# Dividing the attention probabilities ahead of their turn, with the values as the stationary operand

**Profiler page.** How to read it: one execution, slowest core, us unless ns; L and a number is a source line. 1 busy time by engine, 2 the same in 40 slices (tenths; PEclk the granted TensorE clock), 3 DMA queues, 4 the chain that set the end, 5 groups by cost and what they waited for, 6 DMA issues and landing times.

```text
span 2762.6 us, 34390 instructions
## 1 busy us (share of the span) xinstructions
PE 2719.8 (98%) x13798; PEld 2155.7 (78%) x13798; DVE 1147.8 (42%) x1897; ACT 999.2 (36%) x1565; POOL 1212.7 (44%) x601
## 2 busy tenths in 40 slices
PE   7999999999999999999999999999999999999999
PEld 4578888888778776788876778777888887777887
DVE  3257343137540325322114577654224445666311
ACT  4343422342242324332223213565222335666311
POOL 1236035225603541355433345676555555545443
PEclk9999999999999999999999999999999999999999
DMA  9853343125592325044332333324443333222433
GB/s 370 314 170 107 107 123 90 46 90 198 172 118 69 87 66 153 25 118 120 104 89 69 104 87 81 107 69 138 126 118 99 92 92 107 77 77 77 149 114 88
DMA packets 450317, 318.20 MB, mean 115 GB/s; under 512 B 32336, under 2 KB 404816, under 8 KB 447344
## 3 DMA queue, kind: packets, MB, share of 16 engines
q1 hardware_dynamic: 418112, 280.03, 34.6%
q10 hardware_dynamic: 32048, 35.98, 5.6%
HBM read 299.08 MB, written 28.95 MB: 119 GB/s over the span
## 4 chain that ended last, share of the span: by engine, by line
PE 94%; POOL 2%; DVE 1%; issue 1%; ACT 1%; SPq 1%; DMA 1%; DVEq 0%; ACTq 0%; POOLq 0%
PE acc L2044 81%; PE aux L2044 7%; PE ssq L2047 3%; PE ssq L2044 2%; POOL w_lo L1246 1%; PE aux L2047 1%; DMA ada_ring<-in_w_ada 1%; DVE rstd L1544 0%; POOL staged_lo L1263 0%; SPq L711 0%; ACT p_t L1069 0%; DVE p L1654 0%; ACT w_hi L950 0%; DVE gate_rows L1622 0%; POOL sq_sum L1402 0%
## 5 line engine op out<-in xcount | busy, mean ns | idle before, releaser
L1246 POOL TENSOR_TENSOR w_lo<-raw,w_hi 128x1024 fp32r<-128x1024 f32 x362 | 878.1, 2426 | 1290.9 <-ACT w_hi L950 1290.9
L2044 PE MATMUL acc<-h_hi,w_hi 128*128 128x512 f32 (+1 forms) x3232 | 1194.4, 386 | 7.6 <-POOL w_lo L1246 2.8
L2044 PE MATMUL acc<-h_hi,w_lo 128*128 128x512 f32 (+1 forms) x3232 | 1172.4, 380 | 0.0
L2044 PE MATMUL acc<-h_lo,w_hi 128*128 128x512 f32 (+1 forms) x2464 | 872.1, 376 | 0.0
L950 ACT ACTIVATE w_hi<-raw 128x1024 fp32r<-128x1024 f32 x362 | 383.5, 1060 | 1029.8 <-PE acc L2044 1012.6
L2044 PEld LDWEIGHTS acc<-h_hi,w_hi 128*128 128x128 f32 x3232 | 584.6, 188 | 162.6 <-issue 46.1
L2044 PEld LDWEIGHTS acc<-h_hi,w_lo 128*128 128x128 f32 x3232 | 584.1, 188 | 118.7
L2044 PEld LDWEIGHTS acc<-h_lo,w_hi 128*128 128x128 f32 x2464 | 440.2, 188 | 84.5 <-issue 4.1
L2044 PE MATMUL acc<-out_t_lo,w_hi 128*128 128x512 f32 x768 | 299.0, 389 | 0.0
L1544 DVE RECIPROCAL rstd<-rstd 128x512 f32<-128x512 f32 (+1 forms) x29 | 118.0, 4071 | 266.6 <-ACT rstd L998 266.5
L2044 PEld LDWEIGHTS acc<-out_t_lo,w_hi 128*128 128x128 f32 x768 | 144.4, 188 | 28.9
(11 more groups left out here) (258 smaller groups left out, 2482.2 us busy)
## 6 DMA issues: line engine op xcount, KB each, us to landing
raw<-in_w_in SPq DMA_DIRECT2D x52, 1024.0 KB, 6.0
raw<-in_even_w_in SPq DMA_DIRECT2D x41, 1024.0 KB, 5.6
raw<-in_odd_w_in SPq DMA_DIRECT2D x36, 1024.0 KB, 5.6
ada_ring<-in_w_ada SPq DMA_DIRECT2D x32, 1024.0 KB, 6.0
gate_ring<-in_w_ada SPq DMA_DIRECT2D x16, 1024.0 KB, 7.2
raw<-in_w_out SPq DMA_DIRECT2D x16, 1024.0 KB, 5.9
raw<-in_even_w_out SPq DMA_DIRECT2D x16, 1024.0 KB, 5.9
raw<-in_odd_w_out SPq DMA_DIRECT2D x16, 1024.0 KB, 6.7
```

Source lines behind the costliest of these rows:

```text
L1246: G_.tensor_tensor(WL[half][:], RAW[G.rs][:, half * HALF * P:(half + 1) * HALF * P], WH[half][:].bitcast(F32), ALU.subtract).then_inc(S["l ...
L2044: return M.matmul(out_, lhsT, rhs, start=start, stop=stop, skip_group_check=True)
```

**Timings so far.**

| what | value |
|---|---|
| median of 3 runs | 2760.3 us (2757.96 to 2761.34) |
| profiled execution, its own time | 2764.39 us |
| its span | 2762.6 us |
| TensorE matmul busy | 2719.8 us, 98% of the span |
| VectorE / ScalarE / GpSimd busy | 1147.8 / 999.2 / 1212.7 us |
| chain that ended last | TensorE 94% |
| 770 to 812 us (mixer c): TensorE, VectorE, ScalarE busy | 39.08, 26.87, 22.80 of 42 us |
| 535 to 600 us (mixer b): TensorE, VectorE, ScalarE busy | 62.94, 32.29, 32.47 of 65 us |
| 1757 to 1763 us (sparse attention's first units): granted TensorE clock | 0.72 |

**Task.**

```python
s = einsum('bqhgd,bkhd->bhgqk', q, k) * scale    # b: + bias, masked; c: masked to a window, with a sink
p = softmax_with_sink(s, sink)                   # exp(s - max) / (sum [+ exp(sink - max)])
o = einsum('bhgqk,bkhd->bqhgd', p, v) * silu(g)  # a, b, d: 768 keys; c: 512 or 640 keys
```

**Patch.** The probabilities are multiplied by the reciprocal of their row sum in place, on VectorE, before TensorE turns them (`even`). In the output matmul the values become the stationary operand and the turned probabilities move, so that the output arrives turned; `ON`, `out_turn` and `finish_turns` go away, the outputs of alternate units take two places in `AUX`, and the gate multiplication reads them there. VectorE's and ScalarE's orders within a unit change. In the sparse attention VectorE runs the first of a group's middle units (the second unit of all) before the previous group's norm work, and GpSimd waits for a count of norms ahead of one of its picks.

```diff
 # ScalarE
                 for n in range(16):
+                    if n < 15:
+                        exp(n + 1)
                     act.wait_ge(S["t_ready"], u + 1)
                     need(act, "o_ready", u - 1)
                     A.activation(PTS[u % 2][:, 0:nk], SSQ[:, 0:nk], ACT.Copy).then_inc(S["pt_ready"], 1)
-                    if n < 15:
-                        exp(n + 1)
 # VectorE
+                def even(n):
+                    u = U0 + n
+                    c, p = u % 8, PB[u % 2][:, 0:keys(m, n % 4)]
+                    dve.wait_ge(S["p_ready"], u + 1)
+                    if m == "c":
+                        L.link(Vv.tensor_tensor(SM[:, c:c + 1], SM[:, c:c + 1], ES[:, c:c + 1], ALU.add))
+                    L.link(Vv.reciprocal(RI[:, c:c + 1], SM[:, c:c + 1]))
+                    Vv.tensor_scalar(p, p, RI[:, c:c + 1], None, ALU.mult).then_inc(S["p_even"], 1)
                 def finish(n):
-                    dve.wait_ge(S["turned"], u + 1)
+                    dve.wait_ge(S["o_ready"], u + 1)
...
-                    Vv.tensor_tensor(o, AUX[:, 512:512 + P], g, ALU.mult).then_inc(S["out_done"], 1)
+                    at_ = 512 * (n % 2)
+                    Vv.tensor_tensor(o, AUX[:, at_:at_ + P], g, ALU.mult).then_inc(S["out_done"], 1)
                 maxima(0)
                 side(item["last"][1])
                 gates()
+                even(0)
+                maxima(1)
                 for n in range(16):
                     if n < 15:
-                        maxima(n + 1)
-                    if n:
-                        finish(n - 1)
...
-                    Vv.tensor_scalar(ON[u % 2][:], AUX[:, 0:P], RI[:, c:c + 1], None, ALU.mult)\
-                      .then_inc(S["on_ready"], 1)
-                finish(15)
+                        even(n + 1)
+                    if n < 14:
+                        maxima(n + 2)
+                    finish(n)
 # VectorE, sparse attention
-                    if scores_first:
-                        after(prev)
-                    for _, name, s in middle:
+                    for n, (_, name, s) in enumerate(middle):
                         unit[name](s)
+                        if scores_first and n == 0:
+                            after(prev)
 # GpSimd, sparse attention
+                if s == 3:
+                    pool.wait_ge(S["normed"], 9)
 # TensorE
-                    pe.wait_ge(S["p_ready"], u + 1)
+                    pe.wait_ge(S["p_even"], u + 1)
...
-                    if n:
-                        out_turn(n - 1)
                     pe.wait_ge(S["pt_ready"], u + 1)
-                    need(pe, "on_ready", u)
+                    need(pe, "out_done", u - 1)
...
-                        e = mm(AUX[:, 0:P], PTS[u % 2][:, b * P:(b + 1) * P],
-                               vv[:, tile * width + kv * P:tile * width + (kv + 1) * P], b == 0, b == nb - 1)
+                        e = mm(AUX[:, 512 * (n % 2):512 * (n % 2) + P],
+                               vv[:, tile * width + kv * P:tile * width + (kv + 1) * P],
+                               PTS[u % 2][:, b * P:(b + 1) * P], b == 0, b == nb - 1)
                     e.then_inc(S["o_ready"], 1)
-                held.append(out_turn)
```

More of the change, by code:

```diff
@@ L459, in build @@
     PTS = [at(f"p_t{s}", TOK, (186 + 3 * s) * K1) for s in range(2)]
-    ON = [at(f"o_nat{s}", P, 192 * K1 + 512 * s) for s in range(2)]
     GROW = at("gate_rows", D, 180 * K1)
@@ L546, in build @@
             "copied", "fp32_done", "pad_clear", "pad_done", "dve_link", "pool_link",
-            "s_ready", "neg_ready", "p_ready", "t_ready", "pt_ready", "o_ready", "on_ready", "turned", "out_done",
+            "s_ready", "neg_ready", "p_ready", "t_ready", "pt_ready", "o_ready", "p_even", "out_done",
             "bias_ready", "o_hi", "o_lo", "od_hi", "od_lo",
@@ L1042, in exp @@
                         h = n // 4
-                        need(act, "on_ready", u - 7)
+                        need(act, "p_even", u - 7)
                         e = A.activation(ES[:, c:c + 1], NG[:, c:c + 1], ACT.Exp,
@@ L1714, in attend @@
                 gates()
+                even(0)
+                maxima(1)
                 for n in range(16):
-                    u = U0 + n
-                    c = u % 8
                     if n < 15:
-                        maxima(n + 1)
-                    if n:
-                        finish(n - 1)
-                    if m == "d" and n > 4 and n % 4 == 2:
-                        own_lo(n // 4 - 1)
[L1724 to L1729, removed]
-                    Vv.tensor_scalar(ON[u % 2][:], AUX[:, 0:P], RI[:, c:c + 1], None, ALU.mult)\
-                      .then_inc(S["on_ready"], 1)
-                finish(15)
+                        even(n + 1)
+                    if n < 14:
+                        maxima(n + 2)
+                    finish(n)
+                    if m == "d" and n > 4 and n % 4 == 1:
+                        own_lo(n // 4 - 1)
                 if m == "d":
@@ L2176, in second @@
                     need(pe, "aux_free", G.aux)
+                    need(pe, "out_done", FIRST_U["d"])
                     src, swap = {"qn": lambda: (ktile(QR, G.j // 2, SEQ), SWAP_D),
@@ L2217, in step @@
                                            k == 0 and m == 0, k == KT - 1 and m == 2)
-                            if half == 0 and k8 == 1:
-                                finish_turns()
                             if half == 0 and k8 == at_first:
@@ L2239, in _ @@
             step.eng = pe
-            held = []
             def flush(prev, prev2):
@@ L2246, in flush @@
                     second(prev)
-            def finish_turns():
-                while held:
-                    held.pop()(15)
             def attend(item):
@@ L2283, in scores @@
                     e.then_inc(S["s_ready"], 1)
[L2285 to L2289, removed]
                 release(pe, last[0].emptied)
@@ L2481, in x_turn @@
                     pe.wait_ge(S[f"xl{G.j // 4}"], 64)
+                    need(pe, "out_done", FIRST_U["d"] + 16)
                     need(pe, "x_here", G.j - 1)
@@ L2517, in late @@
                             e.then_inc(S["half_done"], 1)
-                        if k == 1:
-                            finish_turns()
                         if k == at_first and prev is not None:
```

**Effect.** New time over old: 1.0026, so close to no change.

The changed kernel takes 2767.92 us (median of 7 runs, 2766.18 to 2769.7) against 2760.3 us (2757.04 to 2761.91): ratio 1.0026, 95% interval 1.0017 to 1.0036. It is 7.6 us slower. Its profiled execution took 2768.26 us by its own time, with a span of 2766.5 us.

The account below looks back on a forecast made before the run. The prediction took TensorE, busy 98% of the span, to bound the kernel. Attentions about 11 us slower, less 5 us from the sparse attention, gave +6 us, 2766 us, range 2754 to 2776.

Parts of the forecast that it names:

- slower by over 0.2%: Whole kernel: the outcome class given the largest chance, 0.45, against 0.36 for within 0.2% and 0.19 for faster.
- The missing turn: Four mixers' attentions: dropping the 128x128 output's turn from TensorE saves 0.11 us a unit, at most 7 us over 64.
- Mixer c loses about 7 us to a loop through VectorE and ScalarE: Mixer c: maxima, exponentials and division without overlap make a unit about 3.3 us instead of 2.87; about 7 us lost.
- Mixer b loses about 2 us: Mixer b, masked too: its VectorE and ScalarE loop is about as long as its TensorE work; about 2 us lost.
- Mixers a and d keep TensorE as their bound: Mixers a and d: TensorE stays the bound, so each gains about 1.5 us.
- The four starts: Start of each attention: first division and second unit's exponentials stand in the way, about 1.3 us each, 5 in all.
- The sparse attention's reordering: Sparse attention: second unit's maxima precede a 3.35 us reciprocal, removing TensorE's 3.46 us wait; 4.5 to 5 us back.
- The strongest way to the other side: All four mixers: divisions fit VectorE's idle time, keeping 7 us of turns and 5 of the wait; 2748 us.

**Why the prediction was right: the loop was there, the sparse attention gave half.**

The prediction was 2766 us with a range of 2754 to 2776, and "slower by over 0.2%" had the largest chance, 0.45; 2767.92 was measured, 7.6 us or 0.28% slower.

**The main cause.** The division of the probabilities ahead of their turn costs more than the turn of the output that it saves. Taking the division out of the changed kernel brought it from 2767.92 to 2758.65 us, and shortened mixer c alone by 6.65 us. ScalarE's new order (exponentials of the next unit ahead of the copy of this one) has a smaller cost when there is no division: putting that order back too brought the time to 2754.42 us, 5.9 us under the kernel before. With the division in place the new order is a gain: putting back that order alone gave 2777.48 us. In c the maxima, the exponentials, the division and the next maxima follow one another on VectorE and ScalarE with no overlap; a unit of 640 keys takes 3.38 us where it took 2.87. The division was taken out whole, so these numbers price its work and its place together.

- *The missing turn gives 0.11 us a unit.* Right: units in a went from 3.397 to 3.285 us and in d from 4.687 to 4.575. With the division left out and ScalarE's order put back the attentions together were 8.8 us shorter, more than the 7 us forecast, because c went from 2.858 to 2.583 us a unit; VectorE's work and order in c changed as well there, and no run says which of the two gave the rest. The swapped operands of the output matmul cost nothing that the traces show: the same count, the same median of 275 ns in a, c and d.
- *Mixer c loses about 7 us to a loop through VectorE and ScalarE, its start not counted.* The loop is right, and so is its length (3.3 us forecast, 3.38 measured for 640 keys). The size is too large: c got 6.25 us longer, but 0.8 of that is its start, which the sum held apart, so the units lost 5.4. Half of them have 512 keys and a loop of 3.07 us.
- *Mixer b loses about 2 us because it has such a loop too, its start not counted.* The step that failed. b got 2.5 us longer, but 2.1 of that is its start; its units went from 3.397 to 3.400 us and lost 0.4 together, nearly all in the last one. What holds them there is not the division either: with it left out they stayed at 3.40 us. They are bound by ScalarE's new order: the copy of a unit waits behind the next unit's exponentials, and a loop over two units of 6.8 us goes through TensorE. With the old order and no division b ran at 3.285.
- *Mixers a and d keep TensorE as their bound and gain about 1.5 us each.* Right: without the starts they gained 1.45 each.
- *The four starts cost about 5 us, for the first division and for the second unit's exponentials.* Right in both causes, and 6.4 us: the first turn comes later by 0.92, 0.92, 0.28 and 1.88 us in a, b, c and d, and the second unit's turn by another 0.63, 1.18, 0.52 and 0.02. With the division left out the first turns of a, b and d came as early as before, and the second ones of a, b and c still came late. About 1 us of d's 1.88 is something the prediction did not have, a division stretched beside GpSimd's work (last section). In a and d the starts ate the whole gain of the units (lengths +0.10 and +0.45). The timeline at the start of b shows both waits, the first line from the kernel before and the others from the changed one:

```profile
539.46 0.87 PE L2047 MATMUL ssq<-ident_sb,p 128*128 128x128 f32 x6 [0.62 <-ACT p L1039]
...
541.27 0.62 DVE L1707 TENSOR_SCALAR p<-p,row_inv 128x768 f32<-128x768 f32 x1
...
541.94 0.88 PE L2051 MATMUL ssq<-ident_sb,p 128*128 128x128 f32 x6 [1.54 <-DVE p L1707]
...
543.25 0.93 ACT L1038 ACTIVATE p<-p,neg_max 128x768 f32<-128x768 f32 x1 [2.28 <-DVE neg_max L1696]
...
544.18 0.79 ACT L1070 ACTIVATE p_t<-ssq 128x768 f32<-128x768 f32 x1
...
545.02 1.60 PE L2048 MATMUL aux<-p_t,v_nat 128*128 128x128 f32 x12 [0.91 <-ACT p_t L1070]
```

- *The sparse attention's reordering gives 4.5 to 5 us.* The term that was mis-sized: 2.5 us. The prediction let a wait of 3.46 us vanish, but the 3.35 us reciprocal still runs on VectorE, one unit later, and the next unit's scores wait 2.33 us for it. About 1.2 us come from the shorter wait; the other 1.3 come from a granted clock that did not fall behind it, and in two of four traces with the new order it did fall. Putting that order back alone cost 3.0 us by the medians.
- *The strongest way to the other side: the divisions find room in VectorE's idle time, 2748 us.* It did not happen. The idle time was there, but inside the chain: in c VectorE idles 0.98 of 3.38 us while it waits for the exponentials that it is about to divide.

The sum forecast +11 for the attentions (+6 for the units, +5 for the starts) and -5 for the sparse attention; the traces show +9.3 (about +3 and +6.4) and -2.5. The loop in c, the largest term, was right; that the total came within 2 us is in part luck: the units cost 3 us less than forecast, the starts 1.4 more, the sparse attention gave 2.5 less, and these errors largely cancelled.

**What to carry to other kernels.**

Work that moves from behind a product to ahead of it changes from work that trails into work that the next step needs; its price is then read from the chain of one round (which engine waits for which, and for how long), not from the engine's share of busy time. In a software pipeline across three engines, write down for each engine its order of rounds n, n+1, n+2 and close every loop by hand: here ScalarE's new order made room for the division (2767.92 us against 2777.48 with the old one) and the same order, with the division left out, cost time (2758.65 against 2754.42). A long operation moved from before one unit to before the next moves its wait along unless that unit has slack for it.

**What the runs showed of the hardware that was not expected.**

**A division that took 1.60 us instead of 0.62.** At the start of mixer d VectorE's multiplication of 768 columns ran beside GpSimd's subtractions; the same instruction a unit later took 0.62 (timeline of the changed kernel):

```profile
1076.34 4.66 POOL L1245 TENSOR_TENSOR w_lo<-raw,w_hi 128x1024 fp32r<-128x1024 f32 x2 [21.09 <-ACT w_hi L949]
...
1079.82 1.60 DVE L1707 TENSOR_SCALAR p<-p,row_inv 128x768 f32<-128x768 f32 x1
...
1081.47 0.88 PE L2051 MATMUL ssq<-ident_sb,p 128*128 128x128 f32 x6 [1.72 <-DVE p L1707]
...
1083.54 0.62 DVE L1707 TENSOR_SCALAR p<-p,row_inv 128x768 f32<-128x768 f32 x1
```

GpSimd's pair of operations ends at 1081.00, and the division 0.42 us later. It is why d's start lost 1.88 us where a's and b's lost 0.92. The Trainium skill, "SBUF — State Buffer", section "SBUF: two separate sides", says that the port pair shared by VectorE and GpSimd is an exclusive lock held for a whole instruction. The trace agrees: the division seems to stand still until GpSimd is done.

The other traces bear it out. In the three kernels that keep the division (the changed one, and those with ScalarE's or the sparse attention's order put back) it began beside a running GpSimd operation five times; it took 1.59 to 1.94 us and ended 0.41 to 0.42 us after GpSimd each time. Sixteen times it began first, 0.36 to 0.61 us ahead of GpSimd, and took 0.62 us. With ScalarE's order put back two of the five fell into mixer b, beside GpSimd's work on the bias; this is the first:

```profile
563.50 2.08 POOL L1305 TENSOR_TENSOR nbr_bias<-nbr_bias,masks_sb 128x896 f32<-128x896 f32 x1 [29.65 <-DMA nbr_bias<-nbr_bias_dram]
564.06 1.94 DVE L1707 TENSOR_SCALAR p<-p,row_inv 128x768 f32<-128x768 f32 x1
```

No run took GpSimd's work away, so the cause is read from these times and not from an experiment.

**A wait with and without a lower clock.** TensorE's clock has two levels, 2.4 GHz (granted 1.00) and 1.2 GHz (0.50); a figure between them means that a window holds some of each. Behind the 3.46 us wait in the kernel before, the granted clock was 0.72 over 1757 to 1763 us; with the sparse attention's order put back it was 0.72 again, behind a wait of the same length. Behind the changed kernel's 2.33 us wait it stayed at 1.00. But with the division left out it was 0.72 over 1756 to 1762 us behind a wait of the same 2.33 us, and so it was with ScalarE's order put back. These are the stretches, of the changed kernel, of the one with the sparse attention's order put back, and of the one with the division left out (PE, PEld, DVE, ACT, POOL busy, then the granted clock, DMA share and GB/s):

```profile
1762.00:1768.00 6.00, 3.67 (x16) 2.50 (x16) 5.96 (x8) 1.56 (x5) 5.30 (x5) 1.00 0.01 1
1768.00:1775.00 7.00, 6.73 (x38) 4.75 (x35) 3.12 (x15) 6.57 (x13) 6.71 (x4) 1.00 0.30 85
```

```profile
1760.00:1766.00 6.00, 4.39 (x13) 3.13 (x14) 4.34 (x12) 2.40 (x8) 5.30 (x5) 0.72 0.02 4
```

```profile
1756.00:1762.00 6.00, 6.00 (x24) 3.83 (x22) 2.54 (x8) 5.94 (x10) 6.00 (x3) 0.72 0.19 47
```

From the end of mixer d to the end of the span the four kernels with the 2.33 us wait took 1614.7 and 1614.8 us where the clock stayed up, and 1616.0 and 1616.1 us where it fell: one such fall goes with about 1.3 us here. The length of the wait alone does not tell whether it comes.

**A stall that no release explains.** In the profiled execution before, TensorE stood still for 2.02 us just behind mixer c, in the middle of a projection, and the granted clock was 0.66 over 813 to 818 us, just behind it:

```profile
812.89 0.28 PE L2044 MATMUL acc<-h_hi,w_hi 128*128 128x256 f32 x1 [2.02 <-issue]
```

From c to d that trace has 259.11 us, and the other five between 255.45 and 255.48. Its own time, 2764.39 us, is 4 us over the median of its kernel. The clock fell here behind a shorter standstill than the 2.33 us that it twice withstood. What TensorE waited for is open; the stall is left out of the account above.
